# Second scan of a fused layer pair: row products with the mask folded in, one exponential a head, chunk order and GpSimd products

## The diff under test

- The row products of a head change. One product has an operand of 72 rows: the high part of a_cum, its low part, and for each chunk one row with minus a_cum of the partition's token, again in two parts. A second product, of the identity with the mask, adds the mask for all four chunks. So PSUM holds the whole exponent, and ACT takes one exponential of 128x512 from PSUM straight into `between`. There are three row banks instead of two.
- The operand's rows are put together during the projection: two memsets and four more operations of DVE, and DMAs from SBUF to SBUF issued by GpSimd. The loads of the mask, the picks and d_skip move there too.
- GpSimd makes x_end, eight products of 128x512, and in `ssd_chunks` the skip term, four products of 128x1024.
- In `ssd_chunks` PE begins with the state of chunk 0 and runs one diagonal part ahead; DVE's work is reordered to match, and the split of w_q comes last.

```diff
+                pool.dma_start(mask, dram["causal_t"]).then_inc(m.consts, 16)
+                pool.dma_start(m.d_skip[:, :], dram["d_skip_2"].broadcast_to([P, SH])).then_inc(m.consts, 16)
+                pool.wait_ge(rows_clear, 2)
+                for at in (0, LOW_AT):
+                    pool.dma_start(m.pick_raw[at:at + SH, :, :], dram["pick"]).then_inc(m.consts, 16)
+                pool.wait_ge(low_ready, 1)
+                pool.dma_start(m.cum_raw[LOW_AT:LOW_AT + SH, :], soft[:, 3, :]).then_inc(m.cum_in, 16)
+                for part, rows_of in enumerate((m.cum[0:SH, :].bitcast(F32), soft[:, 3, :])):
+                    for c in range(TT):
+                        pool.dma_start(m.pick_raw[PAIR_AT + part * TT + c:PAIR_AT + part * TT + c + 1, :, :],
+                                       rows_of[:, c * P:(c + 1) * P]).then_inc(m.cum_in, 16)
...
+                dve.memset(m.cum_raw[:, :], 0.0).then_inc(rows_clear, 1)
+                dve.memset(m.pick_raw[:, :, :], 0.0).then_inc(rows_clear, 1)
...
+            if n == CONSTS:
+                dve.wait_ge(m.consts, 64)
+                dve.tensor_scalar(m.later[:, :], mask, -1.0, float(2 ** 100), ALU.add, ALU.mult)
+                dve.tensor_copy(m.ident_r[:, :], t.ident[:, :])
+                at, own = slice(PAIR_AT, PAIR_AT + 2 * TT), t.ident[PAIR_AT:PAIR_AT + 2 * TT, :]
+                dve.scalar_tensor_tensor(m.cum_raw[at, :].rearrange("p (c s) -> p c s", c=TT),
+                                         own[:, PAIR_AT:PAIR_AT + TT].unsqueeze(2).broadcast_to([2 * TT, TT, P]), -1.0,
+                                         own[:, PAIR_AT + TT:PAIR_AT + 2 * TT].unsqueeze(2).broadcast_to([2 * TT, TT, P]),
+                                         ALU.mult, ALU.subtract)
+                link(dve.tensor_copy(m.pick[0:PAIR_AT, :, :], m.pick_raw[0:PAIR_AT, :, :]))
...
-                link(dve.tensor_tensor_scan(m.a_cum[:, :], keep[:, :], soft[:, 0, :], 0.0, ALU.mult, ALU.add))
+                dve.wait_ge(rows_clear, 2)
+                link(dve.tensor_tensor_scan(m.a_cum, keep[:, :], soft[:, 0, :], 0.0, ALU.mult, ALU.add))
+                link(dve.tensor_copy(m.cum[0:SH, :], m.a_cum))
+                dve.tensor_tensor(soft[:, 3, :], m.a_cum, m.cum[0:SH, :].bitcast(F32), ALU.subtract).then_inc(low_ready, 1)
...
+LOW_AT = 32
+PAIR_AT = 64
+CUM_ROWS = PAIR_AT + 2 * TT
+CUM_LOADS = 16 * (1 + 2 * TT)
...
-    XB, FIRST_TURN = 8, 3
+    XB, FIRST_TURN, ROWS = 8, 2, 3
...
-            pe.wait_ge(cum_ready, 1)
-            pe.wait_ge(pick_ready, 1)
+            pe.wait_ge(m.consts, 64)
+            pe.wait_ge(rows_ready, 1)
+            pe.wait_ge(pairs_ready, 1)
             for r in range(SH):
-                if r >= 2:
-                    pe.wait_ge(masked, r - 1)
-                row = row_bank[r % 2][:, :, :].rearrange("p c s -> p (c s)")
-                pe.matmul(row, pick[:, r, :], cum.high[:, :], start=True, stop=False)
-                pe.matmul(row, pick[:, r, :], cum.low[:, :], start=False, stop=True).then_inc(rows_done, 1)
+                if r >= ROWS:
+                    pe.wait_ge(exps, r - ROWS + 1)
+                row = row_bank[r % ROWS]
+                pe.matmul(row[:, :, :].rearrange("p c s -> p (c s)"), m.pick[:, r, :], m.cum[:, :], start=True, stop=False)
+                pe.matmul(row[:, :, :], m.ident_r[:, :], m.later[:, :].unsqueeze(1).broadcast_to([P, TT, P]), start=False,
+                          stop=True).then_inc(rows_done, 1)
...
+            dve.wait_ge(m.cum_in, CUM_LOADS)
+            dve.tensor_copy(m.cum[:, :], m.cum_raw[:, :]).then_inc(rows_ready, 1)
...
-                link(dve.tensor_tensor(by_head(m.x_dt[:, :, cols]), by_head(m.x_tok[:, :, cols]),
-                                       a_tok[:, :, 0, heads].unsqueeze(3).broadcast_to([P, TT, 2, SHD]), ALU.mult))
-                dve.tensor_tensor(by_head(m.x_end[:, :, cols]), by_head(m.x_dt[:, :, cols]),
-                                  to_end[:, :, heads].unsqueeze(3).broadcast_to([P, TT, 2, SHD]), ALU.mult)
-
-            def hide_later(r):
-                if r == SH - 1:
-                    dve.wait_ge(squared, 2 * TT)
-                dve.wait_ge(rows_done, r + 1)
-                dve.tensor_tensor(m.between[:, r, :, :], row_bank[r % 2][:, :, :],
-                                  later[:, :].unsqueeze(1).broadcast_to([P, TT, P]), ALU.add).then_inc(masked, 1)
-
-            hide_later(0)
+                dve.tensor_tensor(by_head(m.x_dt[:, :, cols]), by_head(m.x_tok[:, :, cols]),
+                                  a_tok[:, :, 0, heads].unsqueeze(3).broadcast_to([P, TT, 2, SHD]),
+                                  ALU.mult).then_inc(x_scaled, 1)
             for r in range(SH):
-                if r + 1 < SH:
-                    hide_later(r + 1)
+                dve.wait_ge(exps, r + 1)
+                dve.tensor_tensor(m.between[:, r, :, :], m.between[:, r, :, :], m.cb[:, r // HPG, :, :], ALU.mult)
                 if FIRST_TURN + 1 <= r < FIRST_TURN + 1 + XB:
                     scaled(r - FIRST_TURN - 1)
-                dve.wait_ge(exps, r + 1)
-                dve.tensor_tensor(m.between[:, r, :, :], m.between[:, r, :, :], m.cb[:, r // HPG, :, :], ALU.mult)
...
+        @block.gpsimd
+        def _(pool):
+            pool.wait_ge(ends_exp, 1)
+            for b in range(XB):
+                cols, heads = slice(b * P, (b + 1) * P), slice(2 * b, 2 * b + 2)
+                pool.wait_ge(x_scaled, b + 1)
+                pool.tensor_tensor(by_head(m.x_end[:, :, cols]), by_head(m.x_dt[:, :, cols]),
+                                   to_end[:, :, heads].unsqueeze(3).broadcast_to([P, TT, 2, SHD]),
+                                   ALU.mult).then_inc(m.x_ended, 1)
...
-            act.wait_ge(consts, 48)
-            act.activation(pick[:, :, :].rearrange("k r p -> k (r p)"), pick_in, ACT.Copy).then_inc(pick_ready, 1)
+            act.wait_ge(m.cum_in, CUM_LOADS)
+            act.activation(m.pick[PAIR_AT:CUM_ROWS, :, :], m.pick_raw[PAIR_AT:CUM_ROWS, :, :], ACT.Copy).then_inc(pairs_ready, 1)
             act.wait_ge(small_moved, 1)
             act.activation(m.e_cum[:, :, :], a_tok[:, :, 1, :], ACT.Exp)
-            act.wait_ge(ends, 1)
-            act.activation(m.e_last[:, :, :], a_last[:, :, :], ACT.Exp)
-            act.activation(to_end[:, :, :], to_end[:, :, :], ACT.Exp).then_inc(ends_exp, 1)
             for r in range(SH):
-                act.wait_ge(masked, r + 1)
-                for c in range(TT):
-                    last = act.activation(m.between[:, r, c, :], m.between[:, r, c, :], ACT.Exp, bias=neg_a[:, c, r:r + 1])
-                last.then_inc(exps, 1)
+                if r == SH - 1:
+                    act.wait_ge(squared, 2 * TT)
+                act.wait_ge(rows_done, r + 1)
+                act.activation(m.between[:, r, :, :], row_bank[r % ROWS][:, :, :], ACT.Exp).then_inc(exps, 1)
+                if r == 0:
+                    act.wait_ge(ends, 1)
+                    act.activation(m.e_last[:, :, :], a_last, ACT.Exp)
+                    act.activation(to_end[:, :, :], to_end[:, :, :], ACT.Exp).then_inc(ends_exp, 1)
...
+        @block.gpsimd
+        def _(pool):
+            def by_head(ap):
+                return ap.rearrange("p (r d) -> p r d", d=SHD)
+            pool.wait_ge(m.consts, 64)
+            for c in range(TT):
+                pool.tensor_tensor(by_head(m.y[:, c, :]), by_head(m.x_tok[:, c, :]),
+                                   m.d_skip[:, :].unsqueeze(2).broadcast_to([P, SH, SHD]), ALU.mult).then_inc(m.skipped, 1)
         @block.tensor
         def _(pe):
-            for c in range(TT):
+            def states(c):
+                if c == 0:
+                    pe.wait_ge(m.x_ended, D // P)
+                if c >= 1:
+                    pe.wait_ge(state_ready, c)
+                for g in range(SG):
+                    last = pe.matmul(s_bank[:, g * G:(g + 1) * G], m.b_tok[:, c, g, :], m.x_end[:, c, g * G:(g + 1) * G],
+                                     start=True, stop=True)
+                last.then_inc(state_done, 1)
+            def diagonal(c):
                 if c >= 2:
                     pe.wait_ge(y_used, c - 1)
                 for r in range(SH):
                     w = slice(r * SHD, (r + 1) * SHD)
                     last = pe.matmul(y_bank[c % 2][:, w], m.between[:, r, c, :], m.x_dt[:, c, w], start=True, stop=True)
                 last.then_inc(diag_done, 1)
...
+            def carry(c):
+                pe.wait_ge(state_ready, c)
+                if c >= 2:
+                    pe.wait_ge(carry_used, c - 1)
+                for g in range(SG):
+                    last = pe.matmul(c_bank[:, g * G:(g + 1) * G], m.conv[:, 10 + g, c * P:(c + 1) * P],
+                                     state[:, c % 2, g, :], start=True, stop=True)
+                last.then_inc(carry_done, 1)
+            states(0)
+            diagonal(0)
+            states(1)
+            diagonal(1)
```

(49 more changed lines are left out.)

## What the kernel has to compute

```python
xdt = (xh * dt[..., None]).reshape(b, nc, CHUNK, SSD_GROUPS, SSD_HPG, SSD_HEAD_DIM)
a_cum = jnp.cumsum((dt * A).reshape(b, nc, CHUNK, SSD_GROUPS, SSD_HPG), axis=2)
seg = a_cum[:, :, :, None] - a_cum[:, :, None, :]
Lmat = jnp.exp(jnp.where(causal, seg, -jnp.inf))
cb = jnp.einsum('bclgn,bcsgn->bclsg', Cc, Bc)
y_diag = jnp.einsum('bclsg,bclsgr,bcsgrp->bclgrp', cb, Lmat, xdt)
decay_states = jnp.exp(a_cum[:, :, -1:] - a_cum)
states = jnp.einsum('bclgn,bclgr,bclgrp->bcgrpn', Bc, decay_states, xdt)
chunk_decay = jnp.exp(a_cum[:, :, -1])
def step(h, inp):                      # scan over the chunks
    s_c, d_c = inp
    return d_c[..., None, None] * h + s_c, h
y_off = jnp.einsum('bclgn,bcgrpn,bclgr->bclgrp', Cc, prev, jnp.exp(a_cum))
y = y_diag + y_off + d_skip * xh
```

## Baseline

| what | value |
|---|---|
| profiled execution | 2924.72 us, its span 2922.9 us |
| PE busy | 2610.8 us (89%) |
| DVE busy | 1855.3 us (63%) |
| ACT busy | 1284.2 us (44%) |
| GpSimd busy | 688.3 us (24%) |
| last matmul of the projection starts | 2236.96 us |
| `ssd_prepare`: first product, first row product | 2238.89, 2244.46 us |
| last product with cb starts | 2278.69 us |
| `ssd_chunks`: first product, first instruction of the next stage | 2280.50, 2321.63 us |
| granted PE clock from 2246.9 to 2286 us | 0.50 |
| granted PE clock from 2286 to 2300 us | 0.78 |

### Its profile

The page is one execution under the profiler, slowest core; times in us unless marked ns, Lnnn a source line. Parts: engine busy times, 40 slices in busy tenths (PEclk is TensorE's granted clock), DMA queues, the critical chain, the costliest instruction groups (busy, mean ns, idle before and its releaser), DMA issues. The chain is left out here.

```text
span 2922.9 us, 32475 instructions
## 1 busy us (share of the span) xinstructions
PE 2610.8 (89%) x11428; PEld 1793.1 (61%) x11428; DVE 1855.3 (63%) x3798; ACT 1284.2 (44%) x2867; POOL 688.3 (24%) x646
## 2 busy tenths in 40 slices
PE   6998987979889777799999999699899798999998
PEld 6876783434444232355555555499687566788887
DVE  6787467776777677777777776554565765433323
ACT  3244235444444444465666655444335354232222
POOL 3210003334444444434444434100000020000000
PEclk9998999999999999999999999899898799999999
DMA  6853047999999999999999999656231102123232
GB/s 242 290 176 119 23 158 308 416 406 409 420 420 404 420 411 421 417 414 419 417 410 417 416 401 417 239 184 194 80 99 35 38 23 94 58 87 101 91 104 72
DMA packets 131731, 750.81 MB, mean 257 GB/s; under 512 B 17408, under 2 KB 17936, under 8 KB 65248
## 3 DMA queue, kind: packets, MB, share of 16 engines
q0 software_dynamic: 81824, 575.43, 48.6%
q1 hardware_dynamic: 49744, 173.30, 17.2%
HBM read 746.57 MB, written 2.10 MB: 256 GB/s over the span
## 5 line engine op out<-in xcount | busy, mean ns | idle before, releaser
L1848 PE MATMUL peer_y<-rows,diag 128*128 128x512 f32 x2048 | 995.8, 613 | 168.2 <-ACT diag L1828 158.7
L1802 DVE CUSTOM_DVE_ANT_0 rows<-rows,hidden 128x1024 f32<-128x1024 f32 x512 | 627.6, 1226 | 359.7 <-DMA rows<-in_peer_table,experts 355.9
L1789 POOL DMA_INDIRECT rows<-in_peer_table,experts x512 | 594.5, 1161 | 985.4 <-PE peer_y L1848 768.1
L1848 PEld LDWEIGHTS peer_y<-rows,diag 128*128 128x128 f32 x2048 | 364.3, 192 | 582.5 <-ACT diag L1828 289.1
L1825 ACT ACTIVATE hid<-hid 128x1 f32<-128x1 f32 x512 | 102.6, 200 | 537.0 <-DVE hid L1802 530.9
L2452 DVE TENSOR_TENSOR piece_w_low<-piece_raw,piece_w_high 128x1024 fp32r<-128x1024 f32 x132 | 161.1, 1223 | 102.7 <-ACT piece_w_high L2447 102.5
L1828 ACT ACTIVATE diag<-ident,hid 128x128 f32<-128x128 f32 x512 | 205.6, 401 | 16.7
L2447 ACT ACTIVATE piece_w_high<-piece_raw 128x1024 fp32r<-128x1024 f32 x132 | 138.5, 1051 | 108.1 <-PE out_bank L152 77.6
L1826 ACT ACTIVATE hid<-hid,gates 128x1 f32<-128x1 f32 x512 | 150.9, 295 | 16.7
L150 PE MATMUL peer_y<-peer_feat_high,early_w_high 128*128 128x256 f32 x352 | 144.0, 409 | 1.4 <-issue 1.4
L426 ACT ACTIVATE proj_w_high<-proj_raw 128x1024 fp32r<-128x1024 f32 (+2 forms) x57 | 57.7, 1013 | 193.8 <-PE proj_pair L152 104.9
(11 more groups left out here) (569 smaller groups left out, 5549.4 us busy)
## 6 DMA issues: line engine op xcount, KB each, us to landing
ada<-in_w_ada POOLq DMA_DIRECT2D x96, 384.0 KB, 5.3
piece_raw<-in_ffn_w_gate SPq DMA_DIRECT2D x44, 512.0 KB, 3.5
piece_raw<-in_ffn_w_up SPq DMA_DIRECT2D x44, 512.0 KB, 4.5
piece_raw<-in_ffn_w_down SPq DMA_DIRECT2D x44, 512.0 KB, 3.6
query_raw<-in_peer_w_query SPq DMA_DIRECT2D x32, 512.0 KB
early_raw<-in_ffn_w_gate SPq DMA_DIRECT2D x22, 512.0 KB
early_raw<-in_ffn_w_up SPq DMA_DIRECT2D x22, 512.0 KB
early_raw<-in_ffn_w_down SPq DMA_DIRECT2D x22, 512.0 KB
```

The costliest lines, as they stand in the source:

```text
L1789: pool.indirect_dma_start(self.rows[:, b, :], None, self.table, bass.IndirectOffsetOnAxis(ap=self.experts[:, unit % self.SETS, n % TOPK:n ...
L1802: dve.tensor_tensor_reduce(out=self.rows[:, b, 0:D], in0=self.rows[:, b, 0:D], in1=self.hidden[:, tile, :], scale=1.0, scalar=0.0, op0=ALU ...
L1848: last = pe.matmul(self.y[self.bank(tile)][:, c * BANK:(c + 1) * BANK], self.diag[:, b, :], self.rows[:, b, D + c * BANK:D + (c + 1) * BAN ...
```

## Forecast, written ahead of the run

The prediction took DVE as the limit in the chunks before, and PE as the limit after the change. Gains of 8 + 2 + 4 = 14 us gave 2924 - 14 = 2910 us, range 2900 to 2920.

## Timing with the edit

The edit saved 0.54% of the run time.

The changed kernel takes 2909.62 us (median of five runs, 2904.03 to 2912.13) against 2923.97 us: 14.35 us less. The ratio is 0.9946, with a 95% interval of 0.9930 to 0.9962. The profiled execution took 2912.13 us, the slowest of its five, with a span of 2910.0 us.

What follows compares the result with a forecast made beforehand.

Steps and rivals of the forecast that it cites:

- 8 us from the head loop: Preparation's head loop: 8 us saved, taken between 5 us less and nearer 12 us less.
- 2 us from its earlier start: Start of the head loop: early constants let the row products begin about 2 us sooner.
- 4 us from the chunks: Chunk stage: earlier chunk 0 states and skip products leaving DVE save 4 us of the 40.7.
- 5 us (PE at 1.2 GHz): Head loop with PE staying at 1.2 GHz: 30 us against 34.9 us, 5 us less.
- 12 us (PE at 2.4 GHz): Head loop if the denser PE stream brings 2.4 GHz: nearer 12 us less.
- PE becomes the limit, at 2.20 us a head: Head loop: row products of 1.15 us and transposes of 1.05 us set a head with a turn at 1.2 GHz.
- ACT at 1.8 us: Head loop if PE reaches 2.4 GHz: ACT sets the pace at about 1.8 us a head.
- GpSimd's products fit inside their stages: Preparation and chunks: eight end scalings take 12.5 us, four skip terms some 12.5 us, both inside their stages.
- removes 5.5 us of end scaling from DVE: Head loop: the end scaling leaves DVE, 5.5 us, beside 10.9 us of masking.
- its case against itself: GpSimd's products take three times as long, slowing DVE; projection weights stall; about 2934 us; chance of slower 0.06.
- PE would set its pace: Chunk stage: PE's products then set the pace; 4 us of the 40.7 taken as gain.
- DVE's first wait of 11.2 us would be filled: Chunk stage: chunk 0 states come 7 us earlier, filling DVE's first wait of 11.2 us.

## Afterwards

### Why the prediction came out right, and what of it did not

The forecast was 2910 us, as 8 us from the head loop, 2 us from its earlier start and 4 us from the chunks. Measured were 2909.62 us, with 9.7, 1.9 and 3.2 us in the profile. The total was right; two steps behind it were not, and the 8 us was a value taken between 5 us (PE at 1.2 GHz) and 12 us (PE at 2.4 GHz). PE did rise to 2.4 GHz, and the loop still did not give 12 us: that the sum fits within 1 us is in part luck.

**The main cause is that DVE has less to do in the head loop, which gave 9.7 of the 14.75 us that the two stages gained in the profile.** Before, DVE had up to four products a head and went through them without a wait in the middle of the loop, 2.52 us a head. The masking addition and the end scaling left it, and its busy time in the loop fell from 30.3 to 22.1 us. With the mask gone and GpSimd's products given back to DVE, the loop takes 24.0 us against 34.9, so the mask and what came with it carry the gain without GpSimd. The mask alone, put back on DVE in the changed kernel, costs 4.1 of the 9.7 us: the loop takes 29.4 against 25.2 us. The other 5.6 us stay in that kernel, and no run tells how they fall to GpSimd's product, the single exponential, the third row bank and the order of ACT's work. In the kernel without the mask on DVE, four exponentials a head instead of one cost 0.4 us in the loop, and row products of 16 rows instead of 72 and 128 cost 1.4 us.

**The measured times bear out less of this than the profiles.** The kernel with the mask back on DVE took 2908.3 us, no more than the 2909.6 us of the changed one; in its profile the chunk stage came out 3.8 us shorter, with PE at 2.4 GHz early. Clear of the spread are two runs: with the chunk stage of before put back alone the kernel took 2917.4 us (lowest 2914.6, against 2912.1 us as the highest of the changed kernel), and with PE's gap filled 2903.2 us.

**"PE becomes the limit, at 2.20 us a head" failed.** It took the 1.2 GHz level for likely in the loop. In the changed kernel PE rose to 2.4 GHz at 2248 us, five us after the first row product; with both products cut to 16 rows it fell to 1.2 GHz at that place, though it was busy without a gap, and there PE was the limit. The next limit was not ACT at 1.8 us, as the forecast had it for 2.4 GHz, but DVE and GpSimd in turn at 2.06 us. That is why the loop gave more than the 5 us of the one case and less than the 12 us of the other.

**"GpSimd's products fit inside their stages" was true, "removes 5.5 us of end scaling from DVE" was not.** They took 1.43 us each, and DVE's scaling with dt beside them went from 0.69 to 1.53 us. The forecast had named this slowing of DVE in its case against itself, but put it at nothing in the sum. Both of GpSimd's jobs put on DVE cost nothing: 2904.3 us, the loop 1.2 us shorter and DVE busy for 20.7 us in it instead of 22.1. The Trainium skill, "GPSIMD Engine Reference", section 1 (Specifications), says that GpSimd shares its SBUF interfaces with VectorE and contends with DVE instructions that have two SBUF inputs; the traces agree: DVE's addition out of PSUM kept 0.68 us beside GpSimd, its product of two SBUF operands took 1.15 to 1.53.

**The early start was sized well, the chunk stage nearly.** The row products start 3.7 us into the stage instead of 5.6. With the chunk stage of before put back alone the stage takes 41.4 us against 38.0, and the kernel 2917.4 us. That PE would set its pace was right. That DVE's first wait of 11.2 us would be filled was true in part: 4.4 us of it are left, and DVE's waits for PE in the stage add up to 12.8 us, against 12.9 before. Of the 4.9 us of skip products that left DVE, 2.1 us came back, as its scaling of the latents slowed beside GpSimd.

**What the forecast missed is the clock with which PE enters the chunks.** In the changed kernel PE stands idle for 9.1 us at the end of the loop, falls to 1.2 GHz there, and stays at it for the first 13 us of the chunk stage. With 32 products that nobody reads put into that gap, the kernel takes 2903.2 us against 2910.2 of the changed one beside it, and the chunk stage 33.4 us against 38.0. The Trainium skill, "TensorE: Matmul & The Clock Gate", "Why this matters for your kernels", warns of idle gaps of PE between bursts of matmuls; the traces agree in that the granted clock was 0.50 at the end of the gap and 1.00 through it where it was filled.

**Open.** The idle time does not place the rise. PE idled 7.9 us without GpSimd's products and 7.6 us with four exponentials a head, and yet they ran the chunk stage in 33.4 and 33.8 us. With the mask on DVE it idled 5.8 us after a loop at 1.2 GHz throughout, and took 34.2 us; with row products of 16 rows it idled only 2.6 us, and took 37.8. The filled kernel, too, fell to 0.50 for 3.4 us inside the stage. So that the filling made the kernel faster is shown; that it did so by the gap alone is not. What differs was not found. Single profiles of these kernels and their medians therefore do not rank them within some 5 us.

### What to carry to other kernels

Before DVE work is given to GpSimd, look at what DVE runs beside it. In this kernel a product of 0.69 us was moved. Where DVE then ran a scaling with two operands in SBUF, that took 0.85 us longer, and the move gave nothing. Where it ran an addition out of PSUM first and the product behind it took 0.47 us longer, something of the move was left. When one engine of a loop gets shorter, look at which engine now stands idle at its end, and at the clock with which PE enters the next stage. An agreeing total says little on its terms: here the main term was a value between two cases, and the measured one was neither. And before a gain is put down to one part of a change, put that part back alone: the mask was worth 4.1 of 9.7 us.

### What the runs showed of the hardware

- GpSimd's products of 128x512 with one broadcast operand took 1.43 us beside DVE's products of two SBUF operands and 1.05 us where DVE read PSUM; those of 128x1024 took 1.90 us with DVE idle. The forecast had priced them from another operation, 1.56 us for 128x512.
- DVE's product of two SBUF operands ended 0.54 us behind GpSimd's in the changed kernel and 0.55 us behind it with the mask on DVE: the two engines went in turn. A scaling with one tensor operand in SBUF was slowed too: that of the latents, 128x256, took 0.76 us in the mean of four, the first of them beside GpSimd's skip products, against 0.35 us before.
- With products of 16 rows PE, busy without a gap, fell to 1.2 GHz and stayed there to the end of its work in the loop (granted clock 0.50 from 2247.4 to 2270 us); with products of 72 and 128 rows in the same number it was at 2.4 GHz within 5 us of the first.
- Work that nobody needs, in PE's idle time, made the kernel 7.1 us faster.
